# Clearing the expert-token buffer inside the dense layer

## What was changed

All 24 blocks are cleared by one call between the loads of the norm's rows and the norm of the dense layer. Before each clear GpSimd waits for a count of finished gate-up halves: one block for each half from the 5th to the 16th, two for each from the 17th to the 22nd. It no longer waits for a clear to land before it issues the next; the wait for all 24 ahead of the scatter stays. The calls in the two mixers are gone.

```diff
--- before.py
+++ after.py
@@ -53,6 +53,7 @@
 PER_EXPERT, FIRST = 35, 8
 PER_PAIR = 2 * PER_EXPERT
 ROWS = (PASSES * NE + 1) * SLOTS
+CLEAR_AT = (*range(5, 17), 17, 17, 18, 18, 19, 19, 20, 20, 21, 21, 22, 22)
 FREE = 8
 LAST1, LAST2 = NE // 2 - 1, PASSES * NE // 2 - 1
 UNITC = 256
@@ -591,11 +592,10 @@
 
                 pool.dma_start(row[:], b_mod[l:l + 1, a * D:(a + 1) * D].broadcast_to([P, D])).then_inc(s["brow_ld"], 16)
 
-            def clear_slots(first, end):
-
-                for E in range(first, end):
-                    if E:
-                        pool.wait_ge(s["zeroed"], 16 * E)
+            def clear_slots():
+
+                for E in range(PASSES * NE):
+                    pool.wait_ge(s["f_gu"], CLEAR_AT[E])
                     rows = slice((E + 1) * SLOTS, (E + 2) * SLOTS)
                     pool.dma_start(slots[rows, :].rearrange("r (a c) -> r a c", a=4),
                                    zeros[0:SLOTS, :].unsqueeze(1).broadcast_to([SLOTS, 4, 256])).then_inc(s["zeroed"], 16)
@@ -610,11 +610,6 @@
                     pool.wait_ge(s["x_ln"], 4)
                 load_rows(2 * l)
                 pool.dma_start(gnorm[:], gla_norm_g[l:l + 1, :].broadcast_to([P, B_DV])).then_inc(s["gn_ld"], 16)
-                pool.wait_ge(s["lg_ps"], NG * l + 2)
-                if l:
-                    clear_slots(16, PASSES * NE)
-                else:
-                    clear_slots(0, 8)
                 for t in range(TT):
                     pool.wait_ge(s["ssq"], l * TT + t + 1)
                     link(pool.tensor_scalar(rms[:, t, :], ssq[:, t, :], 1.0 / B_DV, EPS, ALU.mult, ALU.add))
@@ -627,8 +622,7 @@
             gate_bias(0, 5, g_row)
             pool.wait_ge(s["x_ln"], 2)
             load_rows(1)
-            pool.wait_ge(s["f_gu"], 2 * STEPS - 2)
-            clear_slots(8, 16)
+            clear_slots()
             norm_power(1)
             gate_bias(1, 2, g_row)
             mixer(1)
```

## The program it belongs to

```python
for l in range(DEPTH):                      # DEPTH = 2
    h = x * (1.0 + sc1) + sh1
    y = hybrid_mixer(h, ...)                # attention | GLA; o = rms_norm(o) * silu(bg); y @ w_out
    x = layer_norm(DN_ALPHA * x + (1.0 + g1) * y, ln_g[l, 0], ln_b[l, 0])
    h = x * (1.0 + sc2) + sh2
    if l % 2 == 0:
        y = swiglu(h, ffn_w_gate[j], ffn_w_up[j], ffn_w_down[j])      # D_FF = 2816
    else:
        y = moe_swiglu(h, w_router[j], b_router[j], moe_w_gate[j], moe_w_up[j], moe_w_down[j])
    x = layer_norm(DN_ALPHA * x + (1.0 + g2) * y, ln_g[l, 1], ln_b[l, 1])
```

## Baseline

| what | value |
| --- | --- |
| time, median of 3 runs | 1253.62 us (1253.2 to 1255.18) |
| the profiled execution's own time | 1260.17 us |
| its span in the trace | 1258.4 us |
| TensorE (PE) busy | 1157.7 us, 92% |
| VectorE (DVE) busy | 546.1 us, 43% |
| ScalarE (ACT) busy | 284.2 us, 23% |
| GpSimd (POOL) busy | 62.1 us, 5% |
| granted TensorE clock, mean | 0.973 |
| DMA | 422.69 MB, mean 336 GB/s |
| chain of waits: expert products (L1376, L1390) | 33% and 18% |
| chain of waits: landing of cleared blocks | 8% |

### Profiler output for the unedited kernel

How to read it: one execution, slowest core, us unless ns; L and a number is a source line. 1 busy time by engine, 2 the same in 40 slices (tenths; PEclk the granted TensorE clock), 3 DMA queues, 4 the chain that set the end, 5 groups by cost and what they waited for, 6 DMA issues and landing times.

```text
span 1258.4 us, 25820 instructions
## 1 busy us (share of the span) xinstructions
PE 1157.7 (92%) x11004; PEld 637.1 (51%) x11004; DVE 546.1 (43%) x881; ACT 284.2 (23%) x486; POOL 62.1 (5%) x118
## 2 busy tenths in 40 slices
PE   1889679999998897799999999999999999999986
PEld 1779668778878797642333333333333333333322
DVE  6799688867767997732110110121111101210124
ACT  0556234344335654211010010010100100100100
POOL 2101100000012011010000000000000000000101
PEclk9999889999999998899999999999999999999988
DMA  9976696799855865998999999999999999999991
GB/s 342 302 254 203 224 321 221 288 336 382 277 172 159 291 220 194 382 378 315 413 412 399 410 403 407 412 396 411 411 392 412 413 389 411 412 401 411 412 390 55
DMA packets 156504, 422.69 MB, mean 336 GB/s; under 512 B 20988, under 2 KB 74656, under 8 KB 145120
## 3 DMA queue, kind: packets, MB, share of 16 engines
q1 hardware_dynamic: 146720, 395.16, 82.9%
q0 software_dynamic: 6080, 20.31, 4.6%
q10 hardware_dynamic: 3584, 5.51, 1.3%
HBM read 405.20 MB, written 15.73 MB: 334 GB/s over the span
## 4 chain that ended last, share of the span: by engine, by line
PE 66%; DMA 15%; DVE 9%; SPq 4%; issue 3%; ACT 2%; POOL 1%; DVEq 0%; ACTq 0%
PE bank L1376 33%; PE bank L1390 18%; DMA slots<-zeros 8%; PE bank L340 4%; PE bank L342 3%; PE bank L341 3%; DMA raw_w<-in_moe_w_down_dram 3%; DVE mod_acc L1543 2%; DMA raw_u<-in_ffn_w_up_dram 2%; DMA u_raw<-in_w_in_dram 2%; DVE u_low L1554 2%; PE bank L1264 1%; SPq L427 1%; SPq L379 1%; SPq L487 1%
## 5 line engine op out<-in xcount | busy, mean ns | idle before, releaser
L1376 PE MATMUL bank<-raw_w,xg 128*32 128x512 f32 (+1 forms) x4608 | 461.9, 560 | 5.0 <-DMA raw_w<-in_moe_w_up_dram 3.0
L1376 PEld LDWEIGHTS bank<-raw_w,xg 128*32 128x32 f32 x4608 | 154.4, 110 | 309.4 <-issue 301.9
L1928 DVE TENSOR_TENSOR he<-he,bank 128x256 f32<-128x256 f32 (+1 forms) x72 | 25.7, 383 | 535.6 <-ACT he L901 535.6
L1390 PE MATMUL bank<-raw_w,heT 128*32 128x512 f32 x2112 | 232.9, 596 | 3.0 <-DMA raw_w<-in_moe_w_down_dram 2.9
L1390 PEld LDWEIGHTS bank<-raw_w,heT 128*32 128x32 f32 x2112 | 72.0, 110 | 157.8 <-issue 152.9
L901 ACT ACTIVATE he<-bank 128x256 f32<-128x256 f32 (+1 forms) x72 | 21.3, 367 | 572.9 <-PE bank L1376 572.9
L1543 DVE SCALAR_TENSOR_TENSOR mod_acc<-mod_row,c_act,mod_acc 128x1024 f32<-128x1024 f32 x70 | 89.8, 1283 | 7.7 <-DMA mod_row<-in_w_mod_dram 1.5
L340 PE MATMUL bank<-u_high,hT_H 128*128 128x256 f32 x256 | 75.5, 295 | 2.3 <-DVE u_low L1554 2.3
L341 PE MATMUL bank<-u_low,hT_H 128*128 128x256 f32 x256 | 72.7, 284 | 0.0
L342 PE MATMUL bank<-u_high,hT_L 128*128 128x256 f32 x256 | 72.6, 284 | 0.0
L340 PE MATMUL bank<-gu_H,hT_H 128*128 128x512 f32 x160 | 64.8, 405 | 0.0
(11 more groups left out here) (299 smaller groups left out, 1267.0 us busy)
## 6 DMA issues: line engine op xcount, KB each, us to landing
raw_w<-in_moe_w_down_dram SPq DMA_DIRECT2D x88, 1024.0 KB, 16.8
raw_w<-in_moe_w_gate_dram SPq DMA_DIRECT2D x128, 512.0 KB, 13.1
raw_w<-in_moe_w_up_dram SPq DMA_DIRECT2D x128, 512.0 KB, 15.6
mod_row<-in_w_mod_dram SPq DMA_DIRECT2D x80, 512.0 KB, 6.2
raw_w<-in_moe_w_gate_dram SPq DMA_DIRECT2D x64, 384.0 KB, 11.7
raw_w<-in_moe_w_up_dram SPq DMA_DIRECT2D x64, 384.0 KB, 13.5
u_raw<-in_w_in_dram SPq DMA_DIRECT2D x20, 1024.0 KB, 8.2
raw_d<-in_ffn_w_down_dram SPq DMA_DIRECT2D x11, 1024.0 KB, 9.9
```

Of the source, the lines that this page charges most:

```text
L1376: last = mm(bank[g][32 * q:32 * q + 32, 0:2 * HALF[c]].rearrange("s (m j r) -> s m j r", m=2, r=64), xg[:, i, g, k, :], cols[:, :, :, 64 * ...
L1390: last = mm(bank[3 + g][32 * q:32 * q + 32, :], heT[(par + c) % 2][:, g, 2 * a + b, :], W[:, b, h * 512:(h + 1) * 512], start=(c == 0 and ...
L1928: V.tensor_tensor(h, h, bank[g][:, w:2 * w].rearrange("s (j c b) -> s j b c", b=2, c=32), ALU.mult).then_inc(s["m_hid"], 1)
```

## Expected

Bounds: in both mixers GpSimd's waited clears ahead of rms; in the dense layer a fully busy TensorE and nearly full DMA engines. 1253.6 - 12 + 3 = 1244.6; predicted 1244.5 us, range 1239.5 to 1251.

## On the chip

The kernel now needs 0.84% less time.

The changed kernel took 1242.18 us (median of 8, 1239.17 to 1248.45) against 1252.76 us before on the same chip (median of 8, 1248.96 to 1259.75). The ratio is 0.9916, with a 95% interval of 0.9892 to 0.9941: 0.84% or 10.6 us faster. A later run of the same kernel on another chip gave 0.9917 (0.9889 to 0.9946).

The account below looks back on a forecast made before the run.

Parts of the forecast that it names:

- First mixer: 7 us said: First mixer: without the clears rms ends earlier than the 134.75 us of before, about 7 us gained.
- rms could end near 128 us: First mixer: estimated end of the last rms without clears, since ScalarE's squares lie before 125 us; it ended at 134.75.
- Second mixer: 5 us said: Second mixer: VectorE idle from 478 to 482 us, though TensorE still has work there; estimated gain 5 us.
- Cost in the dense layer: 3 us said: Dense layer: sixteen added blocks come out partly as late weights, above all where two blocks come per half; 3 us.
- sixteen blocks are 20 us of DMA work against roughly 17 us free: Dense layer, 227 to 353 us: the added clears' DMA work exceeds the free DMA time, so part delays weights.
- The rival forecast of 1262 us: Dense layer turns DMA-bound throughout and all 20 us of added transfers lengthen it: about 1262 us; slower was given 0.07.
- the clears cost almost nothing: After the dense layer: the second tile's norm waited for VectorE, not a clear, so no gain was counted there.
- Both gains lie on one chain that leads to the experts: Both mixers: the experts' weight stream starts behind this chain, so the gains should reach the end, 12 us.

## Review

### Why the prediction was right, and where its terms were off

The forecast was 1244.5 us, within 1239.5 to 1251; measured were 1242.18 us. The direction, the place of the gain and its cause held, and the total was within 2.3 us. Of its terms one was too small (the first mixer), one too large (the cost in the dense layer), and a small gain at the end of the dense layer had been put at nothing.

- **The main cause.** In the kernel before, GpSimd went through eight clears in each mixer, each waiting for the one before to land, and came to rms only afterwards; VectorE had nothing to do until then, nor, for 4 us of the first mixer, had TensorE and ScalarE. VectorE waited for rms for 9.2 us in the first mixer and 5.8 us in the second, and for 0.6 and 0.2 us after the change (first trace of each). It is the holding that costs, not the bytes: with all blocks cleared in the dense layer, but GpSimd held in the mixers by thirteen waited clears of one 4 KB row, the waits came back as 10.0 and 7.3 us and the kernel took 1262.53 us, against 1243.83 us for the change and 1253.01 us for the kernel before on that chip.
- **First mixer: 7 us said, 9 to 10 us by the traces.** The norm behind it began at 173.6 and 174.3 us in two traces of before, and at 164.8 and 164.3 us in two of after. The error was an estimate that rms could end near 128 us; it ended at 125.5 us (124.52 + 1.02), because ScalarE's squares were done before 122 us.
- **Second mixer: 5 us said, 2 to 6 us by the traces.** VectorE's wait there was 5.8 us in one trace of before and 2.5 us in another. With only this mixer's clears left where they were the kernel took 1247.52 us (ratio 0.9940, 0.9911 to 0.9970), which fits the 5 us but does not prove them: the eighth clear ends just about when rms is wanted.
- **Cost in the dense layer: 3 us said, none found.** This step failed: "sixteen blocks are 20 us of DMA work against roughly 17 us free", with the DMA engines' share of 0.89 taken as nearly full. From the first tile's norm after the first mixer to the second tile's after the dense layer two traces of before took 214.2 and 214.0 us, and two of after 212.6 and 214.3 us; TensorE's waits for the down projection's weights came to 3.5 and 3.8 us before and 4.3 and 4.0 us after. In the fully used part of the layer the share went from 0.89 to 1.00, but the rate from 309 to 365 GB/s, and TensorE stayed busy for 85.8 and 87.0 of 87 us. A share of busy time near 0.9 did not mean that only a tenth more bytes could be moved; the rate of the expert stage, 403 to 409 GB/s in its steady part, would have been the better measure of what was left. The rival forecast of 1262 us, a dense layer bound by its transfers, fell with this.
- **End of the dense layer: "the clears cost almost nothing" looked at the second tile only.** The first tile's norm was held: in the kernel before it began right behind the last clear, with no wait of its own, 1.5 us after its input in one trace and 1.7 us in the other. ScalarE's conversion with which the second mixer begins came 22.9 and 25.0 us after the last gate-up half, and 22.3 us after it in both traces of the change, so this third place gave 0.6 to 2.7 us that the sum did not have. With the waits put back in the changed kernel, four clears were still to be issued after the last half, that norm was held for 3.5 us, and the kernel took 1249.56 us (0.9955); another part of that loss lay earlier in the layer, and its cause is open. Taking away only the waits and leaving the place gave 1250.85 us (0.9967), because eight clears at once held up a block of weights and ScalarE stood for 5.3 us in the first mixer and 5.4 us in the second. By these two runs the change needs both its halves, the place and the missing waits, which the forecast did not say.
- **Carrying to the end.** "Both gains lie on one chain that leads to the experts" held: the experts began 17.4 us earlier in the first pair of traces and 13.8 us in the second, and where tiny clears in the mixers made them begin 15.6 us later, the traced span was 15.4 us longer. By medians, though, the gain is 10.6 and 9.2 us. The two traced executions of before were 7.4 and 3.5 us above their medians, so the waits read there may be larger than in a usual execution. The forecast's sum was read from such an execution, so part of its closeness is luck: the gain it read off was too large for a usual execution and too small for that one, and the dense cost that it added to the time was not found.

What stays open is why the traced executions of before were long. Its times also scatter more (1249.4 to 1264.3 us over 31 runs) than those of the kernel with the waits removed in place (1249.4 to 1252.0 us over 10), which would fit a chain of waited landings that are not equally long each time. Against it stands that the change, which waits for no landing there, scatters over 9.3 us in 8 runs (1239.17 to 1248.45), nearly as much as the kernel before beside it (10.8 us in 8); and only traced executions show their waits, so this is not shown.

The Trainium skill, on the page "DMA: Bandwidth & Descriptors" in "Anatomy of one DMA", gives a DMA issued by GpSimd a fixed cost of about 2.0 us, most of it the confirmation that the last byte has landed, and a further time of its bytes over 436 GB/s. The trace agrees for the tiny clears, 1.8 us from issue to landing for 4 KB in the median, and roughly for a block alone, 3.3 us where the skill's fit gives about 2.9 us as an estimate; beside other traffic the blocks took up to 7.9 us in the kernel before, which the fit leaves out.

### What to carry to other kernels

A slow queue of background work must not stand in program order ahead of a small task that is on the chain, however idle its engine looks: GpSimd was busy for 5% of the span and still cost some 10 us. To move such work, give it both a place with nothing urgent behind it and no wait that the next task does not need, and space it by a counter of the stage's own progress, since a burst can delay the very weights that the chain is waiting for. Before charging added transfers to a stage, look at the byte rate it reaches against the best of the same kernel, and not only at the DMA engines' share of busy time.

### What the runs showed of the hardware that was not expected

The time to a landing grows far less than the bytes: a waited clear of 4 KB came every 1.84 us while next to nothing else moved (99.21 to 101.05 us, 2 GB/s), one of 384 KB every 3.64 us (368.50 to 372.14 us), 96 times the bytes for twice the time. Beside other traffic even a 4 KB clear took up to 5.7 us from one issue to the next (127.25 to 132.96 us, 300 GB/s).

GpSimd's first arithmetic after a long pause without any instruction was slow: 2.15 us for the first step of rms after 82.7 us, where it takes 0.18 to 0.26 us in the kernel before, and 2.97 instead of 1.05 us for its power after 66.5 us in the second mixer. The second trace showed the same (2.14 and 2.97 us). Before the norms' first steps, behind pauses of up to 45.4 us, it was not there. Right behind clears single small steps were slow too in two traces (0.47 instead of 0.23 us, 1.35 instead of 0.27 us), so a pause is not the only occasion. It cost little here, since VectorE waited only 0.6 us for rms in the first mixer and 0.2 us in the second; no run isolates what causes it.
